# A feed-forward phase with four units of seven block products instead of three

### What is the reference?

```python
D_MODEL, SEQ, DEPTH, D_FF = 1024, 256, 4, 2816

def swiglu(x, w_gu, w_down):
    gate, up = jnp.split(x @ w_gu, 2, axis=-1)
    return (jax.nn.silu(gate) * up) @ w_down

def reference(x, ...):
    for i in range(DEPTH):
        x = x + 0.5 * swiglu(rmsnorm(x, ffn1_norm[i]), ffn1_w_gu[i], ffn1_w_down[i])
        x = x + mixer_i(rmsnorm(x, mix_norm[i]))   # attention, SSD, short convolution, attention
        x = x + 0.5 * swiglu(rmsnorm(x, ffn2_norm[i]), ffn2_w_gu[i], ffn2_w_down[i])
    return rmsnorm(x, final_norm)
```

### What does the change do?

The order of units within each feed-forward phase is another one: S units take the places after the plain unit and after the first S, then comes the half unit, then two S units. `DOWNS` tells how many waiting down blocks each unit takes in. Nothing else is edited; the loops over units, the placement of blocks in staging slots and the number of accumulating DMAs follow from the two lines.

```diff
-UNITS = "PSHSPS"
-DOWNS = (0, 2, 1, 2, 2, 1)
+UNITS = "PSSHSS"
+DOWNS = (0, 2, 2, 1, 2, 1)
```

### What did one profiled run look like?

One profiled execution on the slowest core, in us unless ns is written; L12 is line 12 of the kernel. 1 busy time (PEld: TensorE's weight loads), 2 busy tenths in 40 slices (PEclk: granted clock), 3 DMA queues, 4 the chain that ended last, 5 costly groups with the idle time before them and its releaser, 6 DMA issues.

```text
span 2030.4 us, 25272 instructions
## 1 busy us (share of the span) xinstructions
PE 2000.0 (99%) x10299; PEld 1705.7 (84%) x10299; DVE 1566.5 (77%) x1485; ACT 1185.2 (58%) x1263; POOL 166.4 (8%) x164
## 2 busy tenths in 40 slices
PE   7999999999999999999999999999999999999998
PEld 6888997888888889988888888988888888998886
DVE  6778577878887879968878778778778778567776
ACT  6556576556665666756556556446555546576544
POOL 1000001000000014410001000000001001001000
PEclk9999999999999999999999999999999999999999
DMA  8867534877787485368876867658876867534863
GB/s 268 254 230 228 185 104 129 246 247 228 224 251 210 138 263 141 125 226 237 243 218 192 250 231 194 204 190 247 243 227 190 256 214 232 166 121 129 260 223 108
DMA packets 242183, 419.87 MB, mean 207 GB/s; under 512 B 10668, under 2 KB 92932, under 8 KB 241556
## 3 DMA queue, kind: packets, MB, share of 16 engines
q1 hardware_dynamic: 216020, 363.65, 52.9%
q0 software_dynamic: 26048, 54.61, 14.9%
HBM read 417.14 MB, written 1.08 MB: 206 GB/s over the span
## 4 chain that ended last, share of the span: by engine, by line
PE 87%; DVE 7%; ACT 3%; issue 1%; DMA 1%; POOL 0%; SPq 0%; DVEq 0%; POOLq 0%; ACTq 0%
PE bank L1520 51%; PE bank L1633 22%; PE bank L1526 7%; DVE w_lo L1067 3%; PE bank L1667 2%; DVE arena L1387 2%; ACT w_hi L721 2%; PE bank L1553 1%; PE bank L1804 1%; PE bank L1835 1%; DMA stage<-in_ffn_w_gu 0%; PE bank L1817 0%; ACT arena L965 0%; DMA arena<-seg_rows 0%; DVE arena L1427 0%
## 5 line engine op out<-in xcount | busy, mean ns | idle before, releaser
L1067 DVE TENSOR_TENSOR w_lo<-stage,w_hi 128x2048 fp32r<-128x2048 f32 (+1 forms) x225 | 517.0, 2299 | 161.4 <-ACT w_hi L721 160.2
L1067 DVE TENSOR_TENSOR w_lo<-arena,w_hi 128x2048 fp32r<-128x2048 f32 (+1 forms) x196 | 444.3, 2267 | 167.5 <-ACT w_hi L721 166.7
L721 ACT ACTIVATE w_hi<-stage 128x2048 fp32r<-128x2048 f32 (+1 forms) x225 | 425.4, 1892 | 216.6 <-PE bank L1520 143.0
L721 ACT ACTIVATE w_hi<-arena 128x2048 fp32r<-128x2048 f32 (+1 forms) x196 | 371.9, 1898 | 241.3 <-PE bank L1520 160.0
L1520 PE MATMUL bank<-w_hi,mt_hi 128*128 128x512 f32 x928 | 367.4, 396 | 5.2 <-DVE mt_lo L1274 3.8
L1520 PE MATMUL bank<-w_lo,mt_hi 128*128 128x512 f32 x928 | 361.5, 390 | 0.0
L1520 PE MATMUL bank<-w_hi,mt_lo 128*128 128x512 f32 x928 | 360.9, 390 | 0.0
L1520 PE MATMUL bank<-w_hi,xt_hi 128*128 128x512 f32 x704 | 279.7, 397 | 2.1 <-DVE w_lo L1067 1.6
L1520 PE MATMUL bank<-w_lo,xt_hi 128*128 128x512 f32 x704 | 275.7, 392 | 0.0
L1520 PE MATMUL bank<-w_hi,xt_lo 128*128 128x512 f32 x704 | 251.7, 390 | 0.0
L1520 PEld LDWEIGHTS bank<-w_hi,mt_hi 128*128 128x128 f32 x928 | 174.4, 188 | 40.3 <-DVE mt_lo L1274 4.2
(11 more groups left out here) (213 smaller groups left out, 2802.8 us busy)
## 6 DMA issues: line engine op xcount, KB each, us to landing
arena<-in_ffn_w_gu SPq DMA_DIRECT2D x81, 1024.0 KB, 5.3
stage<-in_ffn_w_gu SPq DMA_DIRECT2D x79, 1024.0 KB, 5.2
stage<-in_ffn_w_down SPq DMA_DIRECT2D x96, 512.0 KB, 4.9
arena<-in_ffn_w_down SPq DMA_DIRECT2D x80, 512.0 KB, 4.9
arena<-in_ffn_w_gu POOLq DMA_DIRECT2D x29, 1024.0 KB, 9.8
stage<-in_ffn_w_gu POOLq DMA_DIRECT2D x19, 1024.0 KB, 9.8
stage<-in_ffn_w_gu SPq DMA_DIRECT2D x18, 512.0 KB, 8.8
stage<-in_sb_w_qkv SPq DMA_DIRECT2D x16, 512.0 KB, 4.6
```

Of the source, the lines that this page charges most:

```text
L721: act.activation(w_hi[q][:, 0:c], stage[s][:, 0:c], ACT.Copy).then_inc(hi_done, 1)
L1067: dve.tensor_tensor(w_lo[q][:, 0:c], stage[s][:, 0:c], w_hi[q][:, 0:c].bitcast(F32), ALU.subtract).then_inc(lo_done, 1)
```

### How long did it take before?

| | |
|---|---|
| time, median of 3 | 2031.96 us (2031.28 to 2492.7) |
| the profiled execution: its time, its span | 2032.11 us, 2030.4 us |
| TensorE (PE) busy | 2000.0 us, 99% of the span |
| VectorE (DVE) busy | 1566.5 us, 77% |
| ScalarE (ACT) busy | 1185.2 us, 58% |
| GpSimd (POOL) busy | 166.4 us, 8% |
| granted TensorE clock | 0.999 |
| HBM read | 417.14 MB |
| the chain that ended last: PE, DVE, ACT | 87%, 7%, 3% |

### Faster or slower?

The edit cost 2.0% of the run time.

The changed kernel takes 2073.14 us (median of 4, 2070.16 to 2073.62) where the kernel before takes 2032.04 us: ratio 1.020, 95% interval 1.0184 to 1.0217. It is 41 us slower, although TensorE has 96 matmuls less to do.

What follows compares the result with a forecast made beforehand. The prediction took TensorE to set the pace in the feed-forward phases. Eight phases, each losing 6.6 us at meetings and saving 2.8 us, gave 30 us more: 2062 us, between 2034 and 2086.

Steps and rivals of the forecast that it cites:

- Step 1: Feed-forward phases: twelve fewer matmuls in each of eight, at 0.23 us between starts, take off 22 us of TensorE work.
- Step 2: Exchanged unit in each feed-forward phase: adds 14 us of VectorE work, most of it falling into VectorE's idle time.
- Step 3: Where two seven-product units meet, twice a phase: waits for VectorE and ScalarE cost TensorE 3.3 us each, 6.6 us a phase.
- Step 4: Down blocks behind each meeting of two seven-product units: they let VectorE catch up; no size given.

### Why was the prediction right in its mechanism and short in one size?

**Main cause of the outcome.** In the new order two seven-product units stand behind each other twice in a phase; call such a place a meeting. There TensorE has seven products of 2.72 us each in a row, and VectorE and ScalarE cannot prepare the second unit's blocks and free the first unit's banks in that time. Each of the 16 meetings loses 3.5 to 3.9 us, about 60 us in all, against 22 us of matmul time saved; the kernel went from 2032.0 to 2073.1 us. The largest single piece is the 2.2 us weight sum that VectorE makes for the second unit in the meeting: with it cut to a few columns there, the kernel took 2036.6 us. That run kept ScalarE's added rounding and the added accumulating reads, so these are not the main cause.

**Step 1, the saving: right.** The prediction priced a matmul by the distance of starts, 0.23 us, not by the 0.39 us listed, and so expected 22 us less TensorE work. In the trace a plain unit's four blocks take 4 x 5.44 us and a seven-product unit's seven take 7 x 2.72 us where nothing waits: 2.72 us less a phase, 21.8 us in all. By the listed 0.39 us it would have been 37 us.

**Step 2, most of the 14 us more VectorE work a phase is free: right.** VectorE's busy time rose by 109 us, 13.6 us a phase. When still more, 143 us of small additions, was put into the kernel before at places where VectorE idled, its busy time rose to 1709.8 us, above the changed kernel's 1675.1 us, and it took 2031.9 us, ratio 1.0003.

**Step 3, where the two units meet: the mechanism right, its size too small by 7 to 16%.** The second unit's first three products are B11, A1 and B22. The prediction had B11 wait 1.7 us for the VectorE sum that frees its bank and stands behind the weight sum, A1 another 0.8 us for its split (ScalarE's rounding and VectorE's remainder), B22 0.6 us, with hand-overs 3.3 us. Measured are 2.17 us by the starts (2.01 us listed as idle) for B11, 0.86 us for A1, 0.34 us for B22 and 0.17 us behind it: 3.54 us where the clock holds and up to 3.94 us where it falls. The bank wait was the mis-sized term. The first unit's last product, A4, was done about 0.25 us earlier than worked out from ScalarE's start (the block behind it starts at 1897.85 us in the kernel before, not at 1898.1), and TensorE started 0.14 us behind the end of VectorE's sum.

**What the prediction left out: the clock.** In 8 of 16 meetings the granted clock fell behind the wait (0.56 on average from 1936 to 1939 us), and B11 took 4.0 to 4.4 us instead of 2.72 us. That looks like up to 1.7 us each. But at full clock A1 had to wait 0.86 us, and B22's start was late too; under a slow B11 these waits vanish. From A4 through the down block the meeting took 21.2 us with the fall and 20.9 us without, so the clock cost about 0.3 us a time, some 2.5 us in all. A loss that runs beside another wait is not to be added to it.

**Step 4, the down blocks behind the meeting let VectorE catch up: right, but they have no room to spare.** The down blocks behind a meeting ran at 5.44 us (up to 5.57 us straight behind a meeting at full clock), and the products after them at 2.72 us. But when one down block was taken from between other products and put into each meeting, the kernel still took 2065.3 us: the bank waits went, and waits for splits took their place, at the second product of the second unit and inside the last two units of a phase. A seven-product unit with its two down blocks is 9 splits and 2 weight sums of 2.2 us and 9 small operations of 0.6 us on VectorE, in all 29.6 us, beside 30.9 us on TensorE (7 x 2.72 + 2 x 5.44 + 0.94 for transposes). That leaves 1.3 us to catch up in. In the old order a plain or half unit lay behind each seven-product unit but the last.

**It is not just the place in the queue.** With the weight sum moved behind the sums that free the bank, the bank wait vanished, A1 waited 4.0 us instead, and the kernel took 2109.7 us; making the weight sum earlier was not tried. Nor is it VectorE alone: with the weight sum and two remainders of a meeting cut, ScalarE was the next one without a gap, a meeting still lost 1.0 us, and the kernel took 2043.1 us. No run went below the time before; that the 22 us are saved is shown by the lengths of the blocks, not by a total.

**The total.** Forecast were 2062 us (2034 to 2086), measured 2073.1 us, a ratio of 1.020, on the border between the outcomes given 0.66 (within 2%) and 0.30 (slower by over 2%). Of the 11 us between, about 7 are the meetings (16 x 0.42 us): the feed-forward phases took 37.3 us more in the profiled execution, where 30 us were forecast. The rest is in two mixers, which the prediction put at nothing. An attention phase took 1.6 us more (near 312 us, behind a 1.9 us wait, the clock was 0.66 from 311 to 316 us), and the SSD phase 2.4 us (near 739 us, where a wait for ScalarE had grown from 1.4 to 2.4 us and the clock was 0.57 from 738 to 742 us). A slow stretch in an attention phase, 1.6 us as well, also came with the idle VectorE work (near 1826 us), in the kernel whose time did not move, so it does not need the new order.

### What carries over to other kernels?

Before an order of work is changed for fewer matmuls, write down for each stretch how long TensorE is busy in it and how long each helper needs in that same stretch; averages over the kernel (VectorE 77% busy here) hide that such units in a row need 96% of it. Price pipelined matmuls by the distance of their starts. And when a helper is short at one place, see where the wait goes: here, moving work back in its queue, or moving filler in from a neighbour, moved the wait, and taking work off the helper there is what helped.

### What did the runs show of the hardware?

I had not expected TensorE's clock to fall in a kernel that keeps it 97% busy. Behind the waits of 2.0 us at the meetings, starts 0.43 us apart followed in 8 of 16 cases; behind the waits of 4.0 us, with the weight sum moved, in 16 of 16; behind the waits of at most 0.6 us, with the weight sum cut, in none of 16. The granted clock was 1.00 from 1928 to 1933 us, ahead of one of the 2.0 us waits, and 0.56 from 1936 to 1939 us, behind it. What sets the eight apart no run shows. A 1.9 us wait in an attention phase was not followed by a fall in the kernel before, and was in the changed one.

The Trainium skill gives, on the page TensorE: Matmul & The Clock Gate, section "Wait — 56ns, not 53.3ns?", start distances of 426.7 ns at the lower clock and 215.7 ns at the upper for 512 columns. The first agrees with the 0.43 us here; at the upper clock this kernel's distance is 0.227 us (12 matmuls in 2.72 us), which is longer than the page's, and the measured one counts here.
